# The first bias of a mixture-of-experts layer: added on TensorE by a selector of 128 rows for full blocks, on VectorE for half blocks

## The chip, the cores and the metric

One core of a Trainium2 chip runs one decoder layer for 1024 tokens of width 1024 in a single launch. The metric is the device time of that launch in microseconds, median of the runs.

## The reference

A token mixer, then a mixture of 32 experts of which each token takes four. Only the expert step matters here:

```python
def clamped_swiglu_expert(xb, w1, b1, w2, b2):
    hgu = xb @ w1 + b1
    g, u = jnp.split(hgu, 2, axis=-1)
    g = jnp.minimum(g, SWIGLU_LIMIT)
    u = jnp.clip(u, -SWIGLU_LIMIT, SWIGLU_LIMIT)
    return ((u + 1.0) * (g * jax.nn.sigmoid(SWIGLU_ALPHA * g))) @ w2 + b2
```

The limit is 7, alpha is 1.702; w1 is 1024 x 2048 for each expert, w2 is 1024 x 1024, everything in float32. The result is weighted by the router's weight and added to the token's row.

## The kernel before

Everything runs in fp32r pairs: a value is split into a rounded high part and the rest, and a product is hi*hi + lo*hi + hi*lo. The **mixer** and the router come first. The router's part ends with tables in SBUF: `pass_tab` says for each pass which expert it takes and how many blocks it has (`nb`), `tab` which tokens. `place(t)` on GpSimd (L705) scatters them into `slot_d`, four scatters for each of eight token tiles.

The **expert loop** then makes a pass for each 192 tokens of an expert. A pass with `nb == 2` has a full block of 128 tokens and a half block of up to 64; with `nb == 1` it has the full block only. `nb == 1` passes are called singles below. Each pass goes through 12 units of weights of 1 MB (4 k-tiles of 128 rows by 512 columns), v = 0 to 11: 0 to 7 are w1, in four chunks `ch` of 512 columns (g, u, g, u), two units each; 8 to 11 are w2. A unit goes its way over four engines:

- SyncE's queue loads unit w into `rawA` or `rawB` (six buffers) once `lo` of the unit six before is done (L599, `w_unit`). Behind units 11, 13, 15 and 17 (counted over the pass and into the next) it loads a chunk of the next expert's first bias, broadcast to 128 partitions, into `b1s` (`b1_chunk`, L603).
- ScalarE copies raw to `whi` (`hi`, L1043) when TensorE has freed the slot, that is four units later.
- VectorE subtracts, `wlo` = raw - whi (`lo`, L1600), three units ahead of TensorE.
- TensorE multiplies (`products`, L2048 to 2050 for the full block, three products per k-tile; L2045 and 2046 for the half block, two). Chunk ch goes into PSUM bank 2*(ch%2), half blocks into the next one.

Between the two layers, for i = 0 (chunks 0 and 1) and i = 1 (chunks 2 and 3): VectorE adds the bias (`bias`, L1635, reads PSUM) and clamps g (L1661); ScalarE takes Tanh of it (`th`, L1144); VectorE makes (th+1)*g (L1666), adds the bias to u and clamps it (L1673), and makes H = (u+1)*g into `u_sb` (L1677). Silu is written as a tanh, the factor 0.5 sits in the router's weights. TensorE transposes H (`hidden_transpose`, L2064, behind units 5 and 8), ScalarE copies it to `HTh` (L1149), VectorE makes `HTl` (L1682), and units 8 and 9 (10 and 11) need the pair of i = 0 (1). The half block's two halves lie on partitions 0 to 63 and 64 to 127 and are added by way of `fold`.

The order on each engine is written out by hand, by v. VectorE: v = 2 bias and clamp of g, lo(5); v = 3 (th+1)*g, lo(6); v = 4 bias, clamp of u and H, lo(7); v = 5 lo(8); v = 6 bias and clamp of g, lo(9); v = 7 (th+1)*g, HTl(0), lo(10); v = 8 bias, clamp and H(1), lo(11); v = 9 HTl(1), lo(12); v = 10 `x_lo` of the next pass, lo(13); v = 11 its half block, lo(14). ScalarE likewise, with hi(v+3), th at v = 2 and 6, HTh at 7 and 9, the next x at 8, the outputs `y_out` at 11 and at the end. TensorE transposes the next pass's tokens `xg` behind units 7 and 10 (L2024, L2018). GpSimd gathers the next tokens and scatters the outputs into `acc_d` with an add. Semaphores named e_ count in each pass by the same amount whatever nb is, `at(i, blk)` being the count that a step waits for.

## Time and profile before

| | us |
|---|---|
| median of 3 runs | 2433.64 (2432.37 to 2439.34) |
| the profiled execution, its device time | 2431.24 |
| its span in the trace | 2429.5 |

| engine | busy, us | share |
|---|---|---|
| PE (TensorE products) | 2132.5 | 88% |
| PEld (weight loads, beside PE) | 1685.9 | 69% |
| DVE (VectorE) | 1860.9 | 77% |
| ACT (ScalarE) | 1295.8 | 53% |
| POOL (GpSimd) | 457.4 | 19% |

The mean granted clock of TensorE is 0.932 over the span; DMA moved 629 MB, 259 GB/s in the mean. The chain that ended last is of little use here: no engine or line holds more than 2% of it, since every engine waits for every other in turn. What is needed is the work of single passes: windows cut at the passes' starts, and each engine's timeline in one of them. A product is shown with its whole way through the array, so a busy PE means that products follow each other, and the distance of their starts is what one costs.

### The profile page before, as it was taken

What the parts mean: (1) busy time and instruction counts of PE and PEld (TensorE: products, weight loads), DVE (VectorE), ACT (ScalarE), POOL (GpSimd) and SP (SyncE); (2) the same over time, 40 slices, a digit from 0 to 9 for tenths busy, and PEclk for the clock granted to TensorE, in tenths of its full rate; (3) what the DMA queues carried; (4) which work ended last, traced back from release to release, by engine and by line L of the source; (5) the groups of instructions that cost most, each with busy time, mean ns of one, the idle gap of its engine ahead of it and who ended that gap; (6) DMA issues with size and microseconds to landing.
All of it is one profiled execution on the core that took longest, in us unless ns stands there. A gap on an engine that the chain in (4) does not pass through costs nothing. (4 is left out here: it accounts for less than half of the span.)

```text
span 2429.5 us, 33062 instructions
## 1 busy us (share of the span) xinstructions
PE 2132.5 (88%) x9378; PEld 1685.9 (69%) x9379; DVE 1860.9 (77%) x1893; ACT 1295.8 (53%) x1248; POOL 457.4 (19%) x374
## 2 busy tenths in 40 slices
PE   5879887973899899999999899899989999999980
PEld 2756556762677777787787788778868777888770
DVE  4576725564779787988888987987898898888895
ACT  2335323223556665656655655665565666555761
POOL 1000001025111222112312211321121312121313
PEclk8989888955899999999999999999999999999995
DMA  8223322257779898978987987998799998987997
GB/s 263 89 70 112 117 84 67 92 177 271 263 255 343 276 334 279 345 255 288 330 292 260 340 296 256 344 359 280 256 339 330 309 352 280 300 264 248 311 370 264
DMA packets 321005, 629.07 MB, mean 259 GB/s; under 512 B 26132, under 2 KB 37140, under 8 KB 320968
## 3 DMA queue, kind: packets, MB, share of 16 engines
q1 hardware_dynamic: 303128, 577.37, 68.8%
q0 software_dynamic: 15520, 47.01, 8.1%
q10 hardware_dynamic: 2320, 4.21, 0.5%
q8 instruction: 21, 0.34, 0.1%
q14 instruction: 16, 0.13, 0.0%
HBM read 587.16 MB, written 41.37 MB: 259 GB/s over the span
## 5 line engine op out<-in xcount | busy, mean ns | idle before, releaser
L1600 DVE TENSOR_TENSOR wlo<-rawB,whi 128x2048 fp32r<-128x2048 f32 x216 | 492.0, 2287 | 134.4 <-ACT whi L1043 134.3
L1600 DVE TENSOR_TENSOR wlo<-rawA,whi 128x2048 fp32r<-128x2048 f32 x219 | 498.7, 2287 | 86.3 <-ACT whi L1043 86.3
L2048 PE MATMUL bank<-whi,xTh 128*128 128x512 f32 x1152 | 459.9, 399 | 17.0 <-DVE wlo L1600 9.2
L1043 ACT ACTIVATE whi<-rawB 128x2048 fp32r<-128x2048 f32 x216 | 408.9, 1913 | 116.9 <-ACTq L1133 34.2
L1043 ACT ACTIVATE whi<-rawA 128x2048 fp32r<-128x2048 f32 x219 | 415.2, 1910 | 99.9 <-PE bank L2046 85.3
L2050 PE MATMUL bank<-whi,xTl 128*128 128x512 f32 x1152 | 452.6, 393 | 0.0
L2049 PE MATMUL bank<-wlo,xTh 128*128 128x512 f32 x1152 | 450.9, 391 | 0.0
L456 POOL DMA_INDIRECT acc_d<-y_sb,idx_s x52 | 97.8, 1882 | 1248.9 <-ACT y_sb L1174 1164.5
L2048 PE MATMUL bank<-whi,HTh 128*128 128x512 f32 x576 | 239.3, 415 | 42.0 <-DVE HTl L1682 42.0
L2048 PEld LDWEIGHTS bank<-whi,xTh 128*128 128x128 f32 x1152 | 216.9, 188 | 73.2 <-DVE wlo L1600 13.5
L2050 PEld LDWEIGHTS bank<-whi,xTl 128*128 128x128 f32 x1152 | 216.8, 188 | 49.9
L2049 PEld LDWEIGHTS bank<-wlo,xTh 128*128 128x128 f32 x1152 | 217.1, 188 | 45.1
L2050 PE MATMUL bank<-whi,HTl 128*128 128x512 f32 x576 | 231.1, 401 | 0.0
L2049 PE MATMUL bank<-wlo,HTh 128*128 128x512 f32 x576 | 229.7, 399 | 0.0
L2046 PE MATMUL bank<-wlo,xTb 128*128 128x512 f32 x512 | 200.1, 391 | 0.0
L2045 PE MATMUL bank<-whi,xTb 128*128 128x512 f32 x512 | 200.1, 391 | 0.0
L2048 PEld LDWEIGHTS bank<-whi,HTh 128*128 128x128 f32 x576 | 110.9, 193 | 69.1 <-issue 46.2
L1117 ACT ACTIVATE fold<-bank 64x512 f32<-64x512 f32 x96 | 57.2, 596 | 181.7 <-PE bank L2046 181.5
L2050 PEld LDWEIGHTS bank<-whi,HTl 128*128 128x128 f32 x576 | 111.0, 193 | 25.5
L2049 PEld LDWEIGHTS bank<-wlo,HTh 128*128 128x128 f32 x576 | 111.5, 194 | 21.7
L1777 PE MATMUL bank<-hTh,whi 128*128 128x512 f32 x224 | 97.1, 434 | 29.7 <-DVE wlo L1248 17.0
L1144 ACT ACTIVATE th<-g_sb 128x512 f32<-128x512 f32 x104 | 63.0, 625 | 111.8 <-DVE g_sb L1661 111.6
(291 smaller groups left out, 3290.1 us busy)
## 6 DMA issues: line engine op xcount, KB each, us to landing
rawA<-in_expert_w_dram SPq DMA_DIRECT2D x219, 1024.0 KB, 7.5
rawB<-in_expert_w_dram SPq DMA_DIRECT2D x219, 1024.0 KB, 8.4
b1s<-in_expert_b_dram SPq DMA_DIRECT2D x148, 256.0 KB, 7.8
rawA<-in_w_ada_dram SPq DMA_DIRECT2D x24, 1024.0 KB, 5.3
rawA<-in_w_in_dram SPq DMA_DIRECT2D x8, 512.0 KB, 6.3
rawA<-in_w_out_dram SPq DMA_DIRECT2D x4, 1024.0 KB, 6.1
T<-in_x_dram SPq DMA_DIRECT2D x16, 256.0 KB, 2.7
x_d<-T SPq DMA_DIRECT2D x16, 256.0 KB, 2.0
```

The source lines that it names most:

```text
L456: pool.indirect_dma_start(acc_d, bass.IndirectOffsetOnAxis(ap=idx_s[0:n, blk:blk + 1], axis=0), y_sb[0:n, blk, :], None, compute_op=ALU.ad ...
L1043: A(unit_hi(v), src, ACT.Copy).then_inc(e_hi, 1)
L1117: A(fold[:, n % 2, :], bk[bank][HB:P, :], ACT.Copy).then_inc(e_fold, 1)
L1144: A(th[0:n, blk, :], g_sb[0:n, blk, :], ACT.Tanh, scale=ALPHA / 2).then_inc(e_th, inc)
L1600: V.tensor_tensor(unit_lo(v), (rawA if v % 6 < 3 else rawB)[:, v % 3, :], unit_hi(v).bitcast(f32), ALU.subtract).then_inc(e_lo, 1)
L1777: mm(dst, ah, bh, start=i == 0, stop=False)
L2045: mm(dst, ab[:, k0 + k, :], wh, start=first, stop=False)
L2046: last = mm(dst, ab[:, k0 + k, :], wl, start=False, stop=done)
L2048: mm(dst, ah[:, k0 + k, :], wh, start=first, stop=False)
L2049: mm(dst, ah[:, k0 + k, :], wl, start=False, stop=False)
L2050: last = mm(dst, al[:, k0 + k, :], wh, start=False, stop=done)
```

## The change

For a full block the first bias is no longer added by VectorE. `b1S` holds the biases of all 32 experts on partitions 0 to 31 as high part and on 32 to 63 as low part, zeros below. `selT` has a column for each pass with ones in the two rows of its expert; GpSimd copies the pass's column to `selc` once the last w1 chunk of the pass before is done. TensorE multiplies with that column, broadcast to 128 columns, as the stationary operand: one more product of 512 columns behind the first of each chunk. Half blocks keep the add on VectorE; `b1s` is now loaded to 64 partitions and only for a next pass that has a half block. VectorE clamps straight from PSUM. ScalarE takes Silu of alpha*g in place of Tanh, (th+1)*g goes, and the router's weights are scaled by 1/alpha in place of 0.5. The order on ScalarE and VectorE changes: HTh(0) comes ahead of th(1) at v = 6, HTh(1) behind hi(11) at v = 8; HTl(0) comes at v = 6 ahead of lo(9); lo(10), HTl(1) and lo(11) follow H(1) at v = 8. Ahead of the loop come two loads of b1 (256 KB each), a memset, a copy and a subtraction for `b1S`, one product and one compare for `selT`, and a small Silu; `place` on GpSimd starts behind the memset, which waits for all eight tiles of h2.

```diff
@@ sync
-                eng.dma_start(b1s[:, ch, :], b1[0, ds(e, 1), col:col + BANK].to_broadcast([P, BANK]))\
+                eng.dma_start(b1s[0:HB, ch, :], b1[0, ds(e, 1), col:col + BANK].to_broadcast([HB, BANK]))\
...
+            for a in range(2):
+                eng.dma_start(b1r[E * a:E * a + E, :], b1[0]).then_inc(s_b1, 16)
...
                                     eng.wait_ge(e_t, 8 * p + 2 * ch + 2)
-                                    b1_chunk(en, ch)
+                                    eng.sem_inc(e_row, 1)
+                                    with eng.If(nbn == 2):
+                                        b1_chunk(en, ch)
+                                    with eng.If(nbn < 2):
+                                        eng.sem_inc(e_b1[ch % 2], 16)
@@ gpsimd
             pool.memset(zt[:, :], 0.0).then_inc(s_rc, 1)
+            pool.wait_ge(s_g, TT)
+            pool.wait_ge(s_rc, ZEROED)
+            pool.memset(b1r[2 * E:P, :], 0.0).then_inc(s_b1, 16)
             for t in range(TT):
                 place(t)
...
             pool.wait_ge(s_pt, 1)
+            pool.wait_ge(s_sel, 1)
+            pool.tensor_copy(selc[:, 0:1], selT[:, 0:1]).then_inc(e_sel, 1)
...
+                            pool.wait_ge(e_main, 8 * p + 8)
+                            pool.tensor_copy(selc[:, 0:1], selT[:, ds(p + 1, 1)]).then_inc(e_sel, 1)
@@ scalar
+                    act.wait_ge(s_b1, 48)
+                    A(b1S[:, :], b1r[:, :], ACT.Copy).then_inc(s_b1h, 1)
                     for v in range(3):
                         hi(0, v)
...
+            A(tiny[:, 1:2], mhalf[:, 0:1], ACT.Silu).then_inc(e_tiny, 1)
...
                         hi(p, v + 3)
+                        if v == 6:
+                            hidden_high(0)
                         i = (v - 2) // 4
                         for blk in blocks:
                             n = rows_of(blk)
-                            act.wait_ge(e_g, 4 * p + at(i, blk))
-                            A(th[0:n, blk, :], g_sb[0:n, blk, :], ACT.Tanh, scale=ALPHA / 2).then_inc(e_th, inc)
+                            act.wait_ge(e_t, 8 * p + at(2 * i, blk))
+                            A(th[0:n, blk, :], g_sb[0:n, blk, :], ACT.Silu, scale=ALPHA).then_inc(e_th, inc)
                         continue
-                    if v in (7, 9):
...
                     if v == 8:
                         x_hi(p + 1, 0)
+                        hi(p, v + 3)
+                        hidden_high(1)
+                        continue
@@ vector
+            dve.wait_ge(s_b1h, 1)
+            V.tensor_tensor(b1S[E:2 * E, :], b1r[E:2 * E, :], b1S[E:2 * E, :].bitcast(f32), ALU.subtract)\
+             .then_inc(s_b1l, 1)
...
+            V.tensor_scalar(selT[:, :], bk[0][:, 0:P], pcol[:, 4:5], None, ALU.is_equal).then_inc(s_sel, 1)
...
                     if blk == 0:
                         dve.wait_ge(e_main, 8 * p + at(ch, blk))
-                        dve.wait_ge(e_b1[ch % 2], 32 * p + 16 * (ch // 2 + 1))
-                        V.tensor_tensor(dst, bk[2 * (ch % 2)][:, :], b1s[:, ch, :], ALU.add).then_inc(e_t, inc)
+                        src = bk[2 * (ch % 2)][:, :]
...
+                    if ch % 2:
+                        V.tensor_scalar(dst, src, LIMIT, -LIMIT, ALU.min, ALU.max).then_inc(e_t, inc)
+                    else:
+                        V.tensor_scalar(dst, src, LIMIT, None, ALU.min).then_inc(e_t, inc)
...
-                    if v in (3, 7):
-                        for blk in blocks:
-                            n = rows_of(blk)
-                            dve.wait_ge(e_th, 4 * p + at(i, blk))
-                            V.scalar_tensor_tensor(g_sb[0:n, blk, :], th[0:n, blk, :], 1.0, g_sb[0:n, blk, :],
-                                                   ALU.add, ALU.mult).then_inc(e_gs, inc)
...
+                            V.scalar_tensor_tensor(u_sb[0:n, blk, :], u_sb[0:n, blk, :], 1.0, th[0:n, blk, :],
                                                    ALU.add, ALU.mult).then_inc(e_H, inc)
...
-                    if v in (7, 9):
...
+                    if v == 6:
+                        hidden_low(0)
...
+                    if v == 7:
+                        continue
+                    if v == 8:
+                        lo(p, 10)
+                        hidden_low(1)
                     lo(p, v + 3)
@@ tensor
+                def bias(dst, ch, sel):
+
+                    col = (ch % 2) * FF + (ch // 2) * BANK
+                    mm(dst, sel, b1S[:, col:col + BANK], start=False, stop=False)
...
                             mm(dst, ah[:, k0 + k, :], wh, start=first, stop=False)
+                            if first and v < 8:
+                                bias(dst, ch, selc[:, 0:1].to_broadcast([P, P]))
...
                     if v == 0:
                         pe.wait_ge(e_xtl, 4 * p + 4)
+                        pe.wait_ge(e_sel, p + 1)
```

## Rows read from the trace of the kernel before

**Rows 1.** Windows by pass; columns: busy us (count), PEclk, DMA share, GB/s; last row: the loop.

```profile
1454.80:1512.80 58.00, 58.00 (x266) 47.40 (x266) 47.16 (x49) 33.50 (x32) 8.58 (x7) 1.00 0.78 258
1512.80:1554.20 41.40, 35.79 (x161) 28.30 (x160) 35.86 (x29) 27.54 (x22) 12.73 (x7) 1.00 0.93 314
1554.20:1592.90 38.70, 35.56 (x162) 28.55 (x161) 35.87 (x29) 26.76 (x21) 9.76 (x7) 1.00 1.04 356
1592.90:1635.90 43.00, 38.86 (x170) 31.05 (x168) 36.89 (x31) 27.44 (x22) 10.80 (x7) 0.92 1.05 348
...
614.70:2370.40 1755.70, 1669.44 (x7552) 1345.33 (x7552) 1486.15 (x1344) 1080.60 (x926) 362.49 (x246) 0.99 0.91 303
```

**Rows 2.** Groups of instructions over the span, shapes apart; and the tile ccol.

```profile
L2048 PE MATMUL bank<-whi,xTh 128*128 128x512 f32 x1152 | 459.9, 399 | 17.0 <-DVE wlo L1600 9.2 <-issue 7.8
...
L2045 PE MATMUL bank<-whi,xTb 128*128 128x512 f32 x512 | 200.1, 391 | 0.0
...
L1666 DVE SCALAR_TENSOR_TENSOR g_sb<-th,g_sb 128x512 f32<-128x512 f32 x72 | 49.2, 683 | 0.0
L1635 DVE TENSOR_TENSOR g_sb<-bank,b1s 128x512 f32<-128x512 f32 x72 | 49.1, 683 | 0.0
...
L1144 ACT ACTIVATE th<-g_sb 128x512 f32<-128x512 f32 x72 | 45.1, 626 | 102.9 <-DVE g_sb L1661 102.8
...
L1661 DVE TENSOR_SCALAR g_sb<-g_sb 128x512 f32<-128x512 f32 x72 | 31.4, 436 | 5.5
...
L1750 PEld LDWEIGHTS bank<-rawA,ccol x32: 185/190/338, 12.6 to 45.6; 128*128 128x128 f32 x32
```

**Rows 3.** Timeline of DVE: start, us, what; passes from 1512.8 and 1554.2.

```profile
1519.79 4.49 DVE L1600 TENSOR_TENSOR wlo<-rawB,whi 128x2048 fp32r<-128x2048 f32 x2 [4.48 <-ACT whi L1043]
...
1558.41 4.52 DVE L1600 TENSOR_TENSOR wlo<-rawB,whi 128x2048 fp32r<-128x2048 f32 x2 [1.78 <-ACT whi L1043]
1562.86 0.68 DVE L1635 TENSOR_TENSOR g_sb<-bank,b1s 128x512 f32<-128x512 f32 x1
...
1563.99 2.29 DVE L1600 TENSOR_TENSOR wlo<-rawB,whi 128x2048 fp32r<-128x2048 f32 x1
```

**Rows 4.** Timeline of PE in the pass from 1554.2: two products, 21 steps apart.

```profile
1572.02 0.39 PE L2050 MATMUL bank<-whi,xTl 128*128 128x512 f32 x1
...
1576.86 0.40 PE L2050 MATMUL bank<-whi,xTl 128*128 128x512 f32 x1
```

**Rows 5.** Timeline of ACT in the passes from 1554.2 and 1592.9.

```profile
1556.46 5.54 ACT L1043 ACTIVATE whi<-rawB 128x2048 fp32r<-128x2048 f32 x3 [1.32 <-ACTq L1133]
...
1615.08 1.93 ACT L1043 ACTIVATE whi<-rawB 128x2048 fp32r<-128x2048 f32 x1 [4.07 <-DMA rawB<-in_expert_w_dram]
```

**Rows 6.** Waits, 800 to 2350 us: us in total, times, longest.

```profile
PE bank L2048 <- DVE HTl L1682: 36.0, 17, 2.9
...
PE bank L2064 <- DVE u_sb L1677: 29.1, 25, 1.7
...
DVE HTl L1682 <- ACT HTh L1149: 6.3, 15, 0.8
```

**Rows 7.** Windows of 4 us with a gather and scatter, and without.

```profile
1562.00:1566.00 4.00, 4.00 (x19) 3.25 (x18) 3.89 (x4) 1.83 (x3) 3.70 (x2) 1.00 1.05 275
...
1578.00:1582.00 4.00, 2.04 (x10) 1.61 (x9) 4.00 (x4) 4.00 (x4) 0.00 (x0) 1.00 1.06 388
```

**Rows 8.** Timelines of POOL and PE ahead of the loop.

```profile
533.53 1.27 POOL L710 DMA_INDIRECT slot_d<-yT  x1 [33.52 <-DVE yT L1541]
...
576.33 0.96 POOL L710 DMA_INDIRECT slot_d<-yT  x1 [0.30 <-issue]
...
585.62 1.01 POOL L725 DMA_INDIRECT xg<-h_d,idx_g  x1 [0.28 <-POOL idx_g L732]
...
598.53 0.98 POOL L740 DMA_INDIRECT spare_d<-tab  x1 [9.34 <-DMA spare_d<-tab]
...
605.22 1.97 PE L2024 MATMUL bank<-ident,xg 128*128 128x128 f32 x8 [4.10 <-ACT acc L1075]
```

More of the change, by code:

```diff
@@ L220, in decoder_kernel @@
         tab = sb("tab", [P, NCOL, 2], i32, back)
+        selT = sb("selT", [P, P], f32r, back)
+        selc = sb("selc", [P, 2], f32r, back)
+        b1S = sb("b1S", [P, 2 * FF], f32r, back)
         mid = Space(held.at)
@@ L225, in decoder_kernel @@
         OH = sb("OH", [P, TT * TOPK, E], f32, mid)
+        b1r = sb("b1r", [P, 2 * FF], f32, mid)
         over = Space(BROWS_AT)
@@ L341, in decoder_kernel @@
         e_b1 = [sem("e_b10"), sem("e_b11")]
+        s_b1 = sem("s_b1")
+        s_b1h = sem("s_b1h")
+        s_b1l = sem("s_b1l")
+        s_sel = sem("s_sel")
+        e_sel = sem("e_sel")
+        e_bias = sem("e_bias")
+        e_row = sem("e_row")
         e_main = sem("e_main")
         e_t = sem("e_t")
-        e_g = sem("e_g")
-        e_u = sem("e_u")
         e_th = sem("e_th")
-        e_gs = sem("e_gs")
+        e_tiny = sem("e_tiny")
         e_H = sem("e_H")
@@ L1099, in _ @@
                     act.wait_ge(s_o, 6 * TT)
+                    act.wait_ge(s_tp2, 2 * TT)
+                    for i in range(2):
+                        act.wait_ge(s_h2d[i], 16 * (TT // 2))
+                    act.wait_ge(s_b1, 48)
+                    A(b1S[:, :], b1r[:, :], ACT.Copy).then_inc(s_b1h, 1)
                     for v in range(3):
@@ L1130, in body, with hidden_high @@
                 blocks = range(nb)
+                def hidden_high(i):
+                    act.wait_ge(e_htp, 4 * p + at(i, 0))
+                    A(HTh[:, 4 * i:4 * i + 4, :], bk[6][:, :].rearrange("p (k s) -> p k s", s=P),
+                      ACT.Copy).then_inc(e_hth, inc)
+                    if nb == 2:
+                        act.wait_ge(e_htp, 4 * p + at(i, 1))
+                        A(HTb[:, 4 * i:4 * i + 4, 0:HB],
+                          bk[7][:, 256 * i:256 * i + 256].rearrange("p (k s) -> p k s", s=HB),
+                          ACT.Copy).then_inc(e_hth, inc)
                 if nb == 1:
@@ L1593, in _ @@
             V.tensor_scalar(pcol[:, 2:3], pcol[:, 2:3], float(2 * PER * E), None, ALU.add).then_inc(s_pcol, 1)
+            link(V.tensor_scalar(pcol[:, 4:5], pid, float(E), float(-E), ALU.is_ge, ALU.mult))
+            link(V.tensor_tensor(pcol[:, 4:5], pcol[:, 4:5], pid, ALU.add))
+            dve.wait_ge(s_b1h, 1)
+            V.tensor_tensor(b1S[E:2 * E, :], b1r[E:2 * E, :], b1S[E:2 * E, :].bitcast(f32), ALU.subtract)\
+             .then_inc(s_b1l, 1)
             dve.wait_ge(s_prow, 1)
@@ L1596, in _ @@
              .then_inc(s_pt, 1)
+            dve.wait_ge(s_tp2, 2 * TT)
+            for i in range(2):
+                dve.wait_ge(s_h2d[i], 16 * (TT // 2))
+            V.tensor_scalar(selT[:, :], bk[0][:, 0:P], pcol[:, 4:5], None, ALU.is_equal).then_inc(s_sel, 1)
             def lo(p, v):
@@ L1627, in body, with clamp @@
                 blocks = range(nb)
-                def bias(ch, blk):
+                def clamp(ch, blk):
                     dst = (u_sb if ch % 2 else g_sb)[0:rows_of(blk), blk, :]
@@ L1639, in bias @@
                         dve.wait_ge(e_fsum, 6 * p + 6 + ch + 1)
-                        V.tensor_tensor(dst, dst, b1s[0:HB, ch, :], ALU.add).then_inc(e_t, inc)
-                    dve.wait_ge(e_t, 8 * p + at(ch, blk))
+                        src = dst
+                    if blk:
+                        dve.wait_ge(e_b1[ch % 2], 32 * p + 16 * (ch // 2 + 1))
+                        V.tensor_tensor(dst, src, b1s[0:rows_of(blk), ch, :], ALU.add).then_inc(e_bias, 1)
+                        dve.wait_ge(e_bias, 4 * p + ch + 1)
+                        src = dst
+                    if ch % 2:
+                        V.tensor_scalar(dst, src, LIMIT, -LIMIT, ALU.min, ALU.max).then_inc(e_t, inc)
+                    else:
+                        V.tensor_scalar(dst, src, LIMIT, None, ALU.min).then_inc(e_t, inc)
                 def y_sum(ch):
@@ L1648, in y_sum, with hidden_low @@
                                     fold[:, ch, :], ALU.add).then_inc(e_fsum, 1)
+                def hidden_low(i):
+                    dve.wait_ge(e_hth, 4 * p + at(i, 0))
+                    V.tensor_tensor(HTl[:, 4 * i:4 * i + 4, :], bk[6][:, :].rearrange("p (k s) -> p k s", s=P),
+                                    HTh[:, 4 * i:4 * i + 4, :].bitcast(f32), ALU.subtract).then_inc(e_htl, inc)
+                    if nb == 2:
+                        dve.wait_ge(e_hth, 4 * p + at(i, 1))
+                        V.tensor_tensor(HTb[:, 4 * i:4 * i + 4, HB:P],
+                                        bk[7][:, 256 * i:256 * i + 256].rearrange("p (k s) -> p k s", s=HB),
+                                        HTb[:, 4 * i:4 * i + 4, 0:HB].bitcast(f32), ALU.subtract)\
+                            .then_inc(e_htl, inc)
                 if nb == 1:
@@ L1658, in body @@
                                 dve.wait_ge(e_H, 4 * p + at(0, blk))
-                            bias(2 * i, blk)
-                            g = g_sb[0:rows_of(blk), blk, :]
-                            V.tensor_scalar(g, g, LIMIT, None, ALU.min).then_inc(e_g, inc)
-                    if v in (3, 7):
-                        for blk in blocks:
-                            n = rows_of(blk)
-                            dve.wait_ge(e_th, 4 * p + at(i, blk))
-                            V.scalar_tensor_tensor(g_sb[0:n, blk, :], th[0:n, blk, :], 1.0, g_sb[0:n, blk, :],
-                                                   ALU.add, ALU.mult).then_inc(e_gs, inc)
+                            clamp(2 * i, blk)
                     if v in (4, 8):
@@ L2003, in _ @@
                     for n in range(3):
-                        last = mm(bk[1][0:1, P * n:P * n + P], pcol[:, n:n + 1], ident[:, :], start=True, stop=True)
+                        mm(bk[1][0:1, P * n:P * n + P], pcol[:, n:n + 1], ident[:, :], start=True, stop=True)
+                    last = mm(bk[0][:, 0:P], pcol[:, 0:1].to_broadcast([P, P]), ident[:, :], start=True, stop=True)
                     last.then_inc(s_prow, 1)
```

37 lines of the change are left out of this document (10 added, 27 removed).

## The prediction

> **What bounds the kernel now.** The page's busy shares (PE 88%, DVE 77%, ACT 53%) are averages over two kinds of pass, so I first cut the expert loop into passes. In the timeline of PE a pass starts where the first xTh product follows the last HT product. The loop holds 36 passes between 614.7 and 2370.4 us: 1152 products of L2048 on xTh are 36 x 32, and 512 of L2045 on xTb are 16 x 32 [rows 2]. So 16 passes have a full and a half block (240 products of 512 columns), and 20 have a full block alone (144). The windows by pass [rows 1] show what differs.
>
> Passes with a half block take 58.0 us and a little more (mean of the 16: 58.3). PE is busy in every microsecond and DVE only 47 of 58 [rows 1]. These are bound by PE, and nothing that DVE saves shortens them.
>
> Passes with a full block alone take 38.7 to 43.0 us (mean of the 20, from the same marks: 41.2; 16 x 58.3 + 20 x 41.2 = 1757, the loop). PE's products start 0.23 us apart (21 steps between 1572.02 and 1576.86, [rows 4]), so 144 need 33.1 us, and with transposes PE has about 35.5 us of work [rows 1]. DVE has 36 to 37 us of it and starts late: the last y_sb of ACT keeps its queue until after the pass has begun, whi of unit 3 starts 2.3 us in (1556.46), and wlo follows at 1558.41, +4.2 us [rows 3, 5]. From there DVE runs all but without a gap: 35.9 of the pass's 38.7 us [rows 1]. PE waits for it at two places: the transposes of u_sb, and HTl before unit 8; over 800 to 2350 us these waits are 29.1 and 36.0 us [rows 6]. Third, DMA is full in these passes, at a share of 1.04 to 1.05, where 1.05 is what it shows when it moves 388 GB/s [rows 1, 7], and in pass 1592.9 a whi waits 4.07 us for its weights [rows 5].
>
> **The change, part by part.**
>
> PE: one more product per full block and chunk: 4 x 36 = 144. The weight load with a broadcast column already exists at L1750: 190 ns median [rows 2], less than the 230 ns from product to product, behind which it hides. So each costs 0.23 us, 0.92 us per pass. In the 16 PE-bound passes that is all on the path: +14.7 us. In the others it is paid only once PE is the bound.
>
> DVE, per full block: four adds of 683 ns with b1s go (L1635, 72 on g_sb and as many on u_sb), two products (th+1)g go (L1666, 683 ns), four clamps stay [rows 2]. The clamps now read PSUM; today they read SBUF at 436 ns. The add of the same shape that reads PSUM is the nearest row, 683 ns, and the far bound is 436; I take 683. Start to start, add and clamp take 1.13 us together today (the add's start at 1562.86 to wlo at 1563.99) [rows 3]; afterwards the clamp alone some 0.6. With two times 0.6 for L1666: 4 x 0.53 + 2 x 0.6 = 3.3 us per pass, 4.3 with clamps at 436 ns. The Trainium skill (VectorE: DVE Perf Modes, section Why PSUM operands drop a tier) says that an fp32 operation with a PSUM operand runs at one element per cycle, where SBUF alone allows two; that speaks for the dearer clamp, and by the cheaper one the 20 passes would give up to 20 us more. Rows 2 show the 436 ns from SBUF, none from PSUM.
>
> ACT: Silu for Tanh, same shape, 626 ns [rows 2]. Bounds: nothing saved, since ACT then only waits longer for DVE (102.9 us of idle stand before these 72), and twice the row, most of which that same idle hides (1.4 us each). I take no difference. HTh moves: the first from behind th(1) to ahead of it, the second from unit 9 to directly behind hi(11), ahead of hi(12). DVE's HTl(0) now stands ahead of lo(9), HTl(1) behind lo(10) and ahead of lo(11). What queues behind these new waits are lo(9) and lo(11); PE wants them one and two units later.
>
> DMA: each b1s issue is 256 KB. A weight unit of 1024 KB takes 1.049 MB / 387 GB/s = 2.7 us, so a b1s takes 0.68 and the four of a pass 2.7; all go where the next pass has no half block, half of them (64 rows) elsewhere. The new branches on SP's queue come ahead of later weight issues; SP waits for lo there anyway.
>
> **A pass with a full block alone, by hand**, from its start, lo 2.2 us apart as in rows 3. lo(3) still starts at +4.2. lo(6) ends at 4.2 + 4 x 2.2 + 0.6 = 13.6, clamp and H(0) at 15.1. PE ends unit 5 at 6 x 2.76 + 3 x 0.23 = 17.3: the wait at the transposes is gone. Units 6 and 7 and eight xg transposes bring PE to 24.6. DVE: lo(7), lo(8) 19.5, clamp and HTl(0) 20.7: the second wait is gone as well. clamp(3) now waits for PE (unit 7, 23.5), H(1) 25.0, PE ends unit 8 at 27.4. lo(10) ends 27.2, then DVE stands for HTh(1) until 28.5: this is the new wait. HTl(1) 29.2, lo(11) 31.4; PE wants it at 33.4. PE ends at 36.3, its own sum (148 x 0.23 + 2.2 of transposes). DVE's lo(12), xTl and lo(13) end at 37.0, so lo(13) falls into the next pass, where it is due at +3.0. So PE becomes the bound here too, DVE little behind.
>
> Four kinds, before and after. After a half-block pass lo(3) starts at +7.0 instead of +4.2 (1519.79 in the pass from 1512.8) [rows 3], since y_sb of the half block is late, which stays: 7 such passes with another single behind, 41.4 [rows 1] to 37.2. Between two singles: 2 passes, 38.7 to 36.4. Ahead of a half-block pass the xTb step, behind lo(13), holds the next start: 29.2 + 3 x 2.2 + 1.2 + 0.65 = 37.7; 5 passes of 40.7 to 37.9 and the one of 43.0 to 38.9. Between two half-block passes: 3 passes, 42.6 to 39.0. First and last pass: 2 us each. Sum: 29.4 + 4.6 + 14.0 + 4.1 + 10.8 + 4 = 66.9 us saved.
>
> **Ahead of the loop.** place() on POOL started at 533.53 and now waits for the last h2 store's source and a memset of b1r, to about 544.5; 32 scatters at 1.27 us then end near 585 instead of 577.3 [rows 8]. The cover: xg was asked for at 585.62 and PE was busy for ACT's acc copies until 605.22 [rows 8], so later gathers, landing near 602 to 605, just fit. e_sel for pass 0 comes behind the two spare_d scatters (the second at 598.53 [rows 8]), each taking some 10 us to land, and some 4 us later than now: near 612, where the loop starts at 614.7. ACT gets b1S, about 1.9 us like a whi, ahead of its acc copies, and a table load. I take +3 us, bounds 0 and +10.
>
> **Sum.** -66.9 + 14.7 + 3 = -49 us. As DMA is nearly full I take back 3: -46. The profiled execution took 2431.2 us (span 2429.5), so 2385; the median of the runs lies 2.4 above it: **2388 us**.
>
> **Rivals.** (a) DMA becomes the bound. In a 4 us window with gather and scatter-add in flight, the share is full but only 275 GB/s move [rows 7], so a single pass asks for 32.5 (weights) + 2.7 (b1s) + about 2.7 for their bytes + 3 for that loss = 40.9 us before, and 38.2 to 39.5 after. Against it: after a half-block pass (share 0.78, [rows 1]) six raw buffers are full, and singles come two or three in a row. If it holds everywhere, the 20 passes save 1.7 us each: -34 + 14.7 + 3: 2417. (b) Slower: DVE's new wait at HTl(0) or HTl(1). DVE stands there for transposes and HTh, with lo(9) and lo(11) behind. By my schedule it stands 1.3 us where PE needs nothing for 2. It decides when it costs more than 3.3 - 0.9 = 2.4 us per single pass; at 3.5, the passes get 1.1 longer: +22 + 14.7 + 3: 2473, less if it strikes only some: 2441 to 2475. Before, HTl waited for HTh only 6.3 us in all, 15 times [rows 6], since DVE came late; that cover goes. (c) All waits vanish, clamps are cheap and the start costs nothing: 20 x (41.2 - 36.4) = 96: -96 + 14.7: 2352. (d) Silu's table is reloaded in each pass: half hidden in th's wait, about 0.8 us for each of 20: 2404. The Trainium skill (ScalarE: Activation LUTs, section Table sets: the hidden batching unit) says that cheap functions such as copy are in every set, by which Copy and Silu alternate without a load; no run here shows Silu yet. That it changes nothing, because the products are skipped, is excluded: the clamps no longer have the bias.
>
> **Chances.** Forecast 0.56 (2374 to 2404 by itself), (a) 0.17, (b) 0.10, (c) 0.09, (d) 0.08. Range 2364 to 2432: its ends leave out most of (b) and (c). A measurement tells 0.3%, 7 us. Faster by more than that: all but (b) and the slow end of (a): 0.84; same 0.07; slower 0.09.
>
> **What would show it.** Right: half-block passes near 59.2 with PE still full; singles 36 to 38 with PE near its full share; PE's waits for u_sb and HTl gone; clamp on bank about 0.68 us; loop start by 620 us. Wrong: whi waiting for rawA or rawB by more than 60 us in sum (a); HTl waiting for HTh over 2 us a time with PE idle at wlo (b); ACT_TABLE_LOAD inside the loop (d); half-block passes longer than 60 us, if the new product costs more than 0.23.

## The result

After the change the median is 2412.96 us (2410.68 to 2414.08, four runs) against 2434.1 for the kernel before beside it: ratio 0.9908, 95% interval 0.9891 to 0.9926. It is faster, by 21 us, where 46 were forecast. The profiled execution took 2413.84 us with a span of 2412.0.

The first view is again that of windows by pass, as in [rows 1]: two singles in a row, a half-block pass, the loop.

```profile
1311.10:1348.20 37.10, 36.37 (x166) 29.23 (x165) 31.86 (x23) 27.66 (x22) 13.20 (x8) 1.00 0.97 331
1348.20:1390.80 42.60, 38.67 (x174) 30.88 (x173) 36.63 (x25) 27.54 (x22) 12.85 (x8) 0.96 1.02 299
1450.40:1509.20 58.80, 58.80 (x270) 48.17 (x269) 43.30 (x41) 33.36 (x32) 10.72 (x8) 1.00 0.71 232
617.90:2351.40 1733.50, 1692.87 (x7696) 1370.81 (x7696) 1361.97 (x1094) 1081.78 (x926) 391.56 (x286) 0.99 0.89 290
```

The single behind a half-block pass (first row) takes 37.1 us and PE is busy 36.4 of them. The next one (second row) takes 42.6, and its DMA share is 1.02 although only 299 GB/s move. The same cut for all passes gives this table (mean us; "cut" is the last column of the experiments below, with the scatter-add reduced):

| kind of pass | count | before | forecast | after | after, cut | before, cut |
|---|---|---|---|---|---|---|
| single, behind half-block, ahead of single | 7 | 41.5 | 37.2 | 37.1 | 37.0 | 41.5 |
| single between half-block passes | 3 | 42.6 | 39.0 | 39.5 | 39.3 | 42.6 |
| single between singles | 2 | 38.7 | 36.4 | 37.2 | 35.7 | 38.6 |
| single behind single, ahead of half-block | 6 | 41.1 | 38.1 | 42.0 | 38.4 | 40.3 |
| first, last pass | 1, 1 | 40.6, 40.2 | 38.6, 38.2 | 41.4, 40.1 | 40.8, 35.9 | 40.4, 38.8 |
| all singles, sum | 20 | 823.3 | 756.4 | 786.3 | 754.9 | 816.8 |
| half-block passes, sum | 16 | 932.4 | 947.1 | 947.2 | 947.5 | 932.4 |

In the fourth row 38.1 is the forecast's 5 x 37.9 and 38.9, over six. The singles gave 37.0 us instead of 66.9; the half-block passes took 14.8, the start 3.2. These three make -19.0; 1.5 us come behind the loop, and -17.5 is the difference of the two spans (2429.5 and 2412.0).

The groups, shapes apart, as in [rows 2]:

```profile
L1708 DVE TENSOR_TENSOR HTl<-bank,HTh 128x512 fp32r<-128x512 f32 x72 | 49.7, 690 | 54.6 <-ACT HTh L1165 54.5
...
L1694 DVE TENSOR_SCALAR u_sb<-bank 128x512 f32<-128x512 f32 x72 | 49.4, 686 | 37.0 <-PE bank L2113 37.0
L1696 DVE TENSOR_SCALAR g_sb<-bank 128x512 f32<-128x512 f32 x72 | 49.2, 684 | 0.0
...
L1188 ACT ACTIVATE th<-g_sb 128x512 f32<-128x512 f32 x72 | 45.2, 628 | 58.7 <-DVE g_sb L1696 58.7
L2127 PE MATMUL bank<-ident,u_sb 128*128 128x128 f32 x288 | 44.2, 276 | 6.3 <-DVE u_sb L1736 6.3
```

The clamps from PSUM take 684 to 686 ns, as taken; Silu takes 628 where Tanh took 626; the idle time ahead of the transposes of u_sb is 6.3 us. The waits between 800 and 2350 us, as in [rows 6]:

```profile
DVE HTl L1708 <- ACT HTh L1165: 50.9, 44, 3.3
ACT whi L1067 <- DMA rawA<-in_expert_w_dram: 50.7, 29, 4.3
...
ACT whi L1067 <- DMA rawB<-in_expert_w_dram: 36.1, 20, 3.7
...
PEld bank L2074 <- issue: 19.0, 14, 2.4
...
PE bank L2074 <- DVE xTl L1665: 13.7, 8, 2.0
...
PE bank L2109 <- DVE HTl L1708: 9.3, 10, 2.3
```

PE's wait for HTl fell from 36.0 to 9.3 us. In its place ACT now stands 86.8 us for weights (before: 6.3 and 25.7). The same pass from 1348.2, first on ACT, then on DVE, then on PE (start, us, what, idle before):

```profile
1364.69 1.92 ACT L1067 ACTIVATE whi<-rawA 128x2048 fp32r<-128x2048 f32 x1 [2.88 <-DMA rawA<-in_expert_w_dram]
1369.11 1.92 ACT L1067 ACTIVATE whi<-rawB 128x2048 fp32r<-128x2048 f32 x1 [2.51 <-DMA rawB<-in_expert_w_dram]
1370.94 0.57 ACT L1165 ACTIVATE HTh<-bank 128x512 fp32r<-128x512 f32 x1
```

```profile
1371.61 0.69 DVE L1708 TENSOR_TENSOR HTl<-bank,HTh 128x512 fp32r<-128x512 f32 x1 [2.08 <-ACT HTh L1165]
...
1384.90 1.28 DVE L1665 TENSOR_TENSOR xTl<-bank,xTh 128x512 fp32r<-128x512 f32 x2
```

```profile
1383.34 0.40 PE L2113 MATMUL bank<-whi,HTl 128*128 128x512 f32 x1
1385.73 0.83 PE L2074 MATMUL bank<-ident,xg 64*128 64x64 f32 x8 [2.00 <-DVE xTl L1665]
1386.49 0.79 PE L2109 MATMUL bank<-whi,HTh 128*128 128x512 f32 x1
1387.09 0.63 PE L2112 MATMUL bank<-wlo,HTh 128*128 128x512 f32 x1
1387.51 0.63 PE L2113 MATMUL bank<-whi,HTl 128*128 128x512 f32 x1
...
1389.59 0.40 PE L2112 MATMUL bank<-wlo,HTh 128*128 128x512 f32 x1
1389.82 0.39 PE L2113 MATMUL bank<-whi,HTl 128*128 128x512 f32 x1
```

A late load holds hi(8), the next one hi(9); HTh(0) stands behind hi(9) on ACT, and DVE, which saved 3 us of work, spends 2.08 of them waiting for HTh. xTl comes 36.7 us into the pass (before, in the pass from 1355.0, 36.0 us), so PE stands 2.0 us ahead of the half block's xg transposes, and the products behind that come 0.42 to 0.43 us apart instead of 0.23. From product to transpose, a gap of 1.6 to 2.4 us appears at this place in all six passes of the kind. In three of the six, 5 to 7 slow products follow it; in two (from 854.3 and from 1918.9) the same 2.0 us of idle time are followed by none, at a granted clock of 1.00; in the sixth, 7 slow products stand behind an earlier wait for HTl.

The first pass, from 617.9, has such a gap as well (1.9 us), although no copy of ScalarE waits for weights in it. VectorE and TensorE near its end:

```profile
648.43 0.69 DVE L1708 TENSOR_TENSOR HTl<-bank,HTh 128x512 fp32r<-128x512 f32 x1 [1.36 <-ACT HTh L1165]
```

```profile
654.27 0.68 PE L2074 MATMUL bank<-ident,xg 64*128 64x64 f32 x8 [1.50 <-DVE xTl L1665]
```

### The profile page after: what moved, and what is told of

Its sections match the earlier page's. It is cut to its first block and busy times, and to the rows that moved or that the text cites. A ratio compares the mean times of both kernels' runs of the same rounds, so it can differ in the third digit from the quotient of the medians.

```text
span 2412.0 us, 33562 instructions
## 1 busy us (share of the span) xinstructions
PE 2158.8 (90%) x9524; PEld 1713.3 (71%) x9525; DVE 1743.2 (72%) x1649; ACT 1300.2 (54%) x1251; POOL 488.2 (20%) x412
## 3 DMA queue, kind: packets, MB, share of 16 engines
q10 hardware_dynamic: 2320, 4.21, 0.5%
## 5 line engine op out<-in xcount | busy, mean ns | idle before, releaser
L1067 ACT ACTIVATE whi<-rawB 128x2048 fp32r<-128x2048 f32 x216 | 409.7, 1915 | 135.3 <-DMA rawB<-in_expert_w_dram 36.1
L465 POOL DMA_INDIRECT acc_d<-y_sb,idx_s x52 | 108.7, 2090 | 665.9 <-ACT y_sb L1211 617.8
L2109 PEld LDWEIGHTS bank<-whi,HTh 128*128 128x128 f32 x576 | 110.3, 192 | 35.6 <-issue 12.7
L797 POOL CAST selc<-selT 128x1 fp32r x36 | 17.0, 471 | 525.4 <-PE bank L2107 375.0
```

What stands on the lines that cost most here:

```text
L465: pool.indirect_dma_start(acc_d, bass.IndirectOffsetOnAxis(ap=idx_s[0:n, blk:blk + 1], axis=0), y_sb[0:n, blk, :], None, compute_op=ALU.ad ...
L797: pool.tensor_copy(selc[:, 0:1], selT[:, ds(p + 1, 1)]).then_inc(e_sel, 1)
L1067: A(unit_hi(v), src, ACT.Copy).then_inc(e_hi, 1)
L2109: mm(dst, ah[:, k0 + k, :], wh, start=first, stop=False)
```

## The experiments

Ratios are to the kernel before on the same chip, with their 95% interval; a mean of a kind is from the profiled run. "The six" are the singles behind a single and ahead of a half-block pass, 42.0 us in the changed kernel. One profile gives this mean only roughly: two of the kernels below that differ ahead of the loop alone have 42.0 and 40.7. A difference of 1.3 us in it says little by itself; 3 us and more do.

**The bias loads.** The changed kernel's b1s loads go to 64 partitions. Three edits, each of the changed kernel alone: load to all 128; load none in the loop; load both halves by 64.

```diff
@@ e1_full_rows: b1_chunk
-                eng.dma_start(b1s[0:HB, ch, :], b1[0, ds(e, 1), col:col + BANK].to_broadcast([HB, BANK]))\
+                eng.dma_start(b1s[:, ch, :], b1[0, ds(e, 1), col:col + BANK].to_broadcast([P, BANK]))\
@@ e3_no_b1s: SyncE's loop
-                                    with eng.If(nbn == 2):
-                                        b1_chunk(en, ch)
-                                    with eng.If(nbn < 2):
-                                        eng.sem_inc(e_b1[ch % 2], 16)
+                                    eng.sem_inc(e_b1[ch % 2], 16)
@@ e5_two_halves: b1_chunk, behind the load
+                eng.dma_start(b1s[HB:P, ch, :], b1[0, ds(e, 1), col:col + BANK].to_broadcast([HB, BANK]))\
+                   .then_inc(e_extra, 16)
```

> The changed kernel, but b1s is loaded to 128 partitions instead of 64, still only ahead of a half-block pass. Theory: after the change the singles ahead of a half-block pass (42.0 us, 37.9 forecast) wait for weights because a load to 64 partitions disturbs the weight packets for about 2 us each, which one to 128 partitions did not do. Then these six passes fall to 39.5 or less, the half-block passes stay at 59.2, and the kernel takes 2395 to 2403 us. Rival: the gathers and the weights alone fill DMA, bytes are what counts: then twice the b1s bytes make it the same or slower, 2413 to 2418 us.

> The changed kernel without any load of b1s inside the loop; half blocks add the first expert's bias, so this part of the result is left wrong. It is the floor of what b1s can cost. Theory (loads to 64 partitions are dear): the singles ahead of a half-block pass reach 38 us, the kernel 2385 to 2395 us. Rival (DMA is full by weights and gathers): they stay above 41 us and the kernel above 2405 us.

> The changed kernel with each b1s load issued as two, to partitions 0 to 63 and to 64 to 127; nobody reads the second. Same bytes as the load to 128 partitions in one. If the height of 64 partitions is what is dear, the cost doubles: six singles ahead of a half-block pass at 45 us or more, the kernel at 2430 to 2450 us. If only bytes count it is like the run with 128 partitions.

Measured: 0.9889 (0.9872 to 0.9905), 0.9892 (0.9875 to 0.9908), 0.9917 (0.99 to 0.9934). The six: 42.0, 41.4, 42.1. All three intervals overlap the change's own. Without any bias load in the loop the six still take 41.4 us, so these loads are not what makes them long.

**The start.** The first run's kernel with selc's first copy ahead of the two spare_d scatters.

```diff
@@ gpsimd, ahead of the loop
             gather(1)
+            pool.wait_ge(s_sel, 1)
+            pool.tensor_copy(selc[:, 0:1], selT[:, 0:1]).then_inc(e_sel, 1)
 
             for i in range(2):
...
-            pool.wait_ge(s_sel, 1)
-            pool.tensor_copy(selc[:, 0:1], selT[:, 0:1]).then_inc(e_sel, 1)
```

> As the run with b1s on 128 partitions, and GpSimd copies the first pass's selector ahead of the two spare scatters instead of behind them. In the changed kernel the loop starts at 617.9 us instead of 614.7 and TensorE waits for selc there. Theory: the loop starts at 615 us or before, 3 us less than the run with 128 partitions alone. Rival: another step of the start is as late, and nothing is gained.

Measured: 0.9897 (0.988 to 0.9914); the loop starts at 623.6 us, later than the 617.9 of the changed kernel. The right one to compare with is the first run (e1_full_rows), whose loop starts at 620.5. The wait of 7.7 us for selc is gone, but PE's transposes of the first tokens, waiting for the gather, began at 612.8 us (609.1 in the first run, 606.5 in the changed kernel), and the products still waited 7.1 us behind them. Nothing is gained there, and what else holds the start stays open. The start also differs between profiles: 617.4 to 623.0 us in the ten of the changed kernel and its edits that leave all ahead of the loop as it is, 614.7 to 617.9 in the four of the kernel before.

**The order on ScalarE and VectorE.** x_lo of the next pass ahead of lo(12) on VectorE; HTh(0) ahead of hi(9) on ScalarE; both and b1s to 128 partitions; and the old order of HTh and HTl in the changed kernel.

```diff
@@ e6_xlo_early: vector
-                    if v == 10:
+                    if v == 9:
                         x_lo(p + 1, 0)
@@ e7_hth_first: scalar
-                        hi(p, v + 3)
                         if v == 6:
                             hidden_high(0)
+                        hi(p, v + 3)
@@ e9_old_order: scalar, and HTl in the same way on vector
-                        if v == 6:
-                            hidden_high(0)
...
+                    if v in (7, 9):
+                        hidden_high(0 if v == 7 else 1)
```

> The changed kernel with xTl of the next pass made by VectorE at v = 9, ahead of lo(12), instead of at v = 10 behind it. Theory: in every single ahead of a half-block pass TensorE waits 1.6 to 2.4 us with the second xg transpose until xTl has freed the bank, and VectorE comes no earlier than before because it stands for HTh. Then that wait falls below 0.6 us, the singles ahead of a half-block pass take 38.5 to 40 instead of 42.0 (after a single) and 37.8 instead of 39.5 (after a half-block pass), the kernel 2390 to 2397 us. Rival (DMA sets these passes, the wait only shows its slack): the passes stay above 41 us, the kernel above 2405.

> The changed kernel with HTh(0) copied by ScalarE ahead of hi(9) instead of behind it. Theory: hi(9) waits for weights from DMA and holds HTh(0) back, and with it HTl(0) and lo(9) on VectorE. Then VectorE's wait for HTh falls from 51 to 30 us or less, and the singles after a single get 1 us shorter: kernel 2400 to 2407 us. Rival: VectorE only waits somewhere else; no difference beyond 3 us.

> Both moves and the load of b1s to 128 partitions in one. If they add: 2380 to 2390 us. If DMA is the floor of the singles: not under 2395.

> The changed kernel with HTh and HTl back at their old places (v = 7 and 9) and lo(10) behind HTl(0), all else as changed. If the new order is what brings VectorE to stand for HTh (51 us), this is as fast or faster: 2400 to 2412 us, with that wait under 15 us. If the new order is what lets HTl be in time, TensorE's wait for HTl returns to 20 us or more and the kernel takes 2420 or more.

| | ratio | the six | behind half-block, ahead of single |
|---|---|---|---|
| x_lo early | 0.9892 (0.987 to 0.9914) | 41.1 | 37.1 |
| HTh(0) first | 0.9906 (0.9881 to 0.993) | 42.6 | 37.1 |
| both, b1s to 128 | 0.9887 (0.9866 to 0.9908) | 41.1 | 37.1 |
| old order | 0.9917 (0.9895 to 0.9938) | 40.7 | 39.3 |

HTh(0) first halved the wait of HTl for HTh (50.9 to 25.9 us) and gave nothing. x_lo early removed the 2 us gap and the slow products behind it, and a gap of 2.0 to 2.3 us from product to product appeared at the end of the same passes, in three of them with slow products behind it. The old order costs 2.1 us in each of the seven passes where DMA is ahead, and in the six it is no worse. So the new order pays where weights are there; in the six something else ends last, and moving steps only moves the gap.

In the first pass the new order costs. With the old one it takes 38.6 us, as forecast, and with the new one 40.2 to 41.7 in all fourteen profiles of the changed kernel and its edits that were taken with it. The gap ahead of the half block's xg transposes is not there with the old order (xTl comes 34.3 us into the pass, not 35.5).

**The bytes.** Inside the loop, each weight unit is fetched only by half, in the changed kernel and in the one before; and only two of the twelve units by half in the changed one.

```diff
@@ w_unit (third kernel: part and v in (3, 9))
+                if part and True:
+                    dst, src = dst[:, 0:2, :], src[:, 0:2, :]
                 eng.dma_start(dst, src).then_inc(e_raw[v % 6], 16)
```

> The changed kernel, but inside the expert loop each weight unit is fetched only by half: its first two k-tiles of four, 512 KB in place of 1024; the other half of the buffer keeps the weights of an earlier unit. All products, copies and subtractions stay, so the time is that of the same work with half the weight bytes (this part of the computation is wrong in the output). Question: do the weight loads hold the singles ahead of a half-block pass at 42.0 us? Theory DMA: whi's waits for rawA and rawB (87 us in all in the changed kernel) are what makes them long. Then these waits vanish, those six passes fall from 42.0 to 38 or 39, the first and the last fall by 1 to 2 each, and the loop gets 25 to 32 us shorter than in the changed kernel: about 2385 us. Theory order: the order of the steps on VectorE and ScalarE holds them, and the waits for rawA and rawB only fill time that is lost anyway. Then they stay within 1 us of 42, and the time is 2405 to 2413.

> The kernel before with the same cut: inside the loop each weight unit is fetched only by half (the output is wrong by that), all else stays. It says what the kernel before costs without the limit of the weight loads, and so what the change alone is worth on the other engines. Theory DMA: singles of the kernel before are bound by VectorE, as forecast, with DMA close behind: half the bytes bring them from a mean of 41.2 to 40 or 41, the time to 2405 to 2430, and the changed kernel with the same cut is 30 to 45 us faster than this one, near the forecast gain of 46. Theory order: this kernel gains under 5 us, and the gap between the two cut kernels stays near the 21 us that the uncut ones show.

> The changed kernel with only two of a pass's twelve weight units (3 and 9) fetched by half, 11 MB in place of 12 for each pass, about 2.7 us of full DMA (the output is wrong by that). Theory DMA: a single that follows another asks for more than its own length, so each byte taken away shortens it: singles ahead of a half-block pass fall by 2 to 2.7 us, from 42.0 to 39.3 to 40, and the loop by 12 to 18 us: about 2397 us. Theory order: no difference over 0.5 us in any kind of pass, 2411 to 2414 us.

Measured: 2387.3 us, 0.981 (0.9794 to 0.9826); 2426.7, 0.9972 (0.9961 to 0.9984); 2406.9, 0.9899 (0.9883 to 0.9916). With half the bytes the change is worth 39 us, and the six take 39.0. In the pass that answers to the one from 1348.2 the share falls to 0.82 and the clock is full:

```profile
1342.20:1381.80 39.60, 37.02 (x174) 29.68 (x172) 35.89 (x25) 28.26 (x23) 14.46 (x8) 1.00 0.82 205
```

So the weights' loads do hold these passes. The third run, though, did not come out as that theory had it: with one MB less the six stay at 42.0 and ACT's waits for weights only fall from 86.8 to 73.6 us, while the singles between singles fall to 35.7 and the last pass to 36.3. The bytes of the weights are not all of it.

**The gather and the scatter-add.** The changed kernel with 16 rows instead of 128 and 64 in each gather, and in each scatter-add; and the kernel before with the latter.

```diff
@@ e15_gather16: gpsimd's loop
-                            gather(0)
+                            gather(0, 16)
                             with pool.If(nbn == 2):
-                                gather(1)
+                                gather(1, 16)
@@ e16_scatter16 and e18_before_scatter16: scatter
-            n = rows_of(blk)
+            n = 16
```

> The changed kernel, but inside the loop each gather fetches only 16 tokens' rows, in place of 128 and 64 (the others keep old values, so the output is wrong by that). The gather's 0.8 MB and its time at the head of the pass go; weights, scatter-add and all engine work stay. Theory gather: the gather's packets slow the weight loads beside them; without them singles ahead of a half-block pass fall from 42.0 to 39 or 40, and the time to 2390 to 2400. Theory weights alone: 0.8 MB less is 2 us of full DMA, and as with one MB less the six passes stay within 0.5 us of 42; the time is 2403 to 2409, as with that cut.

> The changed kernel, but each scatter-add of outputs adds only 16 rows, in place of 128 or 64 (most of the output is wrong by that). Its packets, the start of the pass's slow stretch, go; the gather and the weights stay. Theory scatter-add: its read and write in memory is what slows the weights; singles ahead of a half-block pass fall from 42.0 to 39 or 40, the time to 2390 to 2400. Theory gather: they stay at 41 or more, since the gather comes later in the same stretch, and the time is 2403 to 2410. In both cases first and last pass get shorter.

> The kernel before with each scatter-add cut to 16 rows (most of the output is wrong by that), the control for the changed kernel with the same cut, which took 2384.8 us. Theory: the kernel before is held by VectorE in its singles, so it gains little from freer DMA, as with half the weight bytes (7 us): 2422 to 2430, and the change alone is then worth 37 to 45 us, near the forecast of 46. Rival: the scatter-add costs both kernels the same 28 us; then this run comes to 2400 to 2408, and the change stays worth some 20.

| | time, us | ratio | the six | all singles |
|---|---|---|---|---|
| changed, gather cut | 2397.3 | 0.9843 (0.9826 to 0.9859) | 40.7 | 772.4 |
| changed, scatter-add cut | 2384.8 | 0.9794 (0.9778 to 0.9811) | 38.4 | 754.9 |
| before, scatter-add cut | 2424.8 | 0.9963 (0.9949 to 0.9978) | 40.3 | 816.8 |

The scatter-add's cut takes the six down by 3.6 us, the gather's by 1.3, which is no more than profiles differ by; in the time the gather counts too, since 0.9843 (0.9826 to 0.9859) lies below the changed kernel's 0.9891 to 0.9926. Both move the same rows. With the scatter-add cut the changed kernel comes to 2384.8 us, near the forecast of 2388, and the kernel before gains only 8. The cut does not work by way of GpSimd: in the pass shown below the next gather is issued 9.6 us after the pass's start with it, and 9.5 without. Weight loads, issue to landing, with the scatter-add whole and cut (both over the whole execution):

```profile
rawA<-in_expert_w_dram SPq DMA_DIRECT2D x219, 1024.0 KB, 8.9
rawB<-in_expert_w_dram SPq DMA_DIRECT2D x219, 1024.0 KB, 9.1
```

```profile
rawA<-in_expert_w_dram SPq DMA_DIRECT2D x219, 1024.0 KB, 7.3
rawB<-in_expert_w_dram SPq DMA_DIRECT2D x219, 1024.0 KB, 7.3
```

And ACT's waits for them with it cut, 800 to 2350 us:

```profile
ACT whi L1067 <- DMA rawA<-in_expert_w_dram: 8.2, 9, 1.4
ACT whi L1067 <- DMA rawB<-in_expert_w_dram: 5.0, 8, 1.2
```

13.2 us instead of 86.8. The DMA queues show where it goes: q0 is GpSimd's queue, q1 holds the weights (packets, MB, share of 16 engines; first whole, from 640 to 2350 us, then cut, from 640 to 2320).

```profile
q1 hardware_dynamic: 228171, 451.41, 78.3%
q0 software_dynamic: 13808, 44.88, 10.9%
```

```profile
q1 hardware_dynamic: 228727, 452.48, 79.1%
q0 software_dynamic: 9120, 25.67, 4.9%
```

The weights' packets took 1339 and 1329 us of all 16 engines, nearly the same. Those of GpSimd took 186 and 82: the 19.2 MB that went cost 104 us, near 3 us a pass, where the weights' rate (451.41 MB in 1339 us, 337 GB/s) would give 57. So most of what the cut gave back is the scatter-add's own time on the DMA engines. Windows of 4 us, 8 to 12 us into the same pass, with the scatter-add whole, then cut:

```profile
1356.00:1360.00 4.00, 4.00 (x19) 3.30 (x18) 3.66 (x3) 2.45 (x4) 3.18 (x2) 1.00 1.05 270
```

```profile
1352.60:1356.60 4.00, 4.00 (x19) 3.25 (x18) 3.63 (x4) 2.59 (x3) 3.19 (x2) 1.00 1.04 383
```

The share is full in both; 270 GB/s move in the one and 383 in the other. This pair of windows is the widest apart: four us later it is 296 against 227 (share 1.05 and 0.97), and over the pass's first 24 us the means are 281 and 302 GB/s.

**One step of GpSimd moved.** In a single, a scatter of 128 rows of 8 bytes to spare_d stands in for the half block's output. In the timeline of POOL in the changed kernel it comes behind the scatter-add, with the next gather behind it:

```profile
1349.92 3.22 POOL L465 DMA_INDIRECT acc_d<-y_sb,idx_s  x1 [12.55 <-ACT y_sb L1211]
1353.45 2.08 POOL L811 DMA_INDIRECT spare_d<-wcur,idx_s  x1 [0.30 <-issue]
1355.54 1.37 POOL L780 COPY idx_g<-tab 128x2 uint32 x1
1357.72 2.81 POOL L744 DMA_INDIRECT xg<-h_d,idx_g  x1 [0.82 <-POOL idx_g L780]
...
1365.28 0.78 POOL L794 COPY idx_s<-tab 128x2 uint32 x1 [2.16 <-DMA spare_d<-wcur,idx_s]
```

```diff
@@ gpsimd's loop, behind the copy of wcur
+                            with pool.If(nb == 1):
+                                pool.wait_ge(e_w, 2 * p + 2)
+                                pool.sem_inc(e_go, 1)
+                                pool.indirect_dma_start(spare_d, bass.IndirectOffsetOnAxis(ap=idx_s[:, 1:2], axis=0),
+                                                        wcur[:, :], None).then_inc(e_scat, 16)
...
                             scatter(pool, 0)
-                            pool.indirect_dma_start(spare_d, bass.IndirectOffsetOnAxis(ap=idx_s[:, 1:2], axis=0),
-                                                    wcur[:, :], None).then_inc(e_scat, 16)
```

> The changed kernel, computing all, with one step of GpSimd moved: the scatter of 128 rows of 8 bytes to spare_d, which each single makes in place of the half block's output, goes out in the middle of the pass, when its indices are there, and no longer behind the scatter-add at the pass's end, where the next gather stands behind it. In the trace of the changed kernel it takes GpSimd 2.1 us there and another 2.2 us of waiting for its landing later. If the late gather is what holds singles behind singles (TensorE waits for it by 1.0 to 2.2 us at +23.1 us in them), the gather lands 2 us earlier, that wait goes, and these passes fall from 42.0 to 40.5 or 41, the sum by 8 to 15 us: 2400 to 2406. If the weight loads alone hold them, whi only waits that much longer, and the time stays at 2411 to 2414. What could cost: the small scatter now lies in the weights' way in the middle of the pass, below 1 us.

> A version that computes all, with what the runs so far point to: b1s loaded to 128 partitions (half-block passes only), HTh(0) ahead of hi(9) on ScalarE, xTl of the next pass one step earlier on VectorE, and the small scatter moved ahead as in the run of this part alone. Without that last part the combination had a ratio of 0.9887. If the gather's delay is a cause, it now adds 5 to 10 us: ratio 0.985 to 0.987, about 2400 us. If not: 0.9885, as before.

> The kernel before, computing all, with the small scatter to spare_d moved ahead of the scatter-add, as in the changed kernel where that brought a ratio of 0.9865 instead of 0.9908. If it only helps where DMA and the gather are the limit, it brings the kernel before less than 5 us (0.998 to 1.000). If it helps both alike, 0.995 to 0.996, 2421 to 2423 us.

Measured: in the changed kernel 2401.6 us, 0.9865 (0.9849 to 0.9882); with b1s to 128 partitions, HTh(0) first and x_lo early 2394.1 us, 0.9829 (0.9813 to 0.9845); in the kernel before 0.9981 (0.9971 to 0.9991). The kernel before gains 4 us and the changed one some 10 (0.9908 to 0.9865), so this step too is worth more where DMA is late. In the first, singles between singles fell to 36.0 and the last pass to 36.7; the six only to 41.5. One of them took 43.8: it is the only one of the six that is third in a row of singles. ScalarE stands 3.50 and 4.32 us for weights there and TensorE 4.1 us for HTl. The same pass took 43.0 us in the kernel before, where it was the longest of the six, 41.8 in the changed one and 38.1 with the scatter-add cut. In the second the six take 39.9, and two of the sixteen half-block passes take 60.5 us where they took 58.8 and 58.9. This second version computes the whole result and beats both kernels; its ratio was expected at 0.985 to 0.987.

## Why the prediction was wrong

**The half-block passes: right.** +0.92 us each was forecast, 58.3 became 59.2, +14.8 us in all.

**The prices on VectorE and ScalarE: right.** The clamp from PSUM was taken at 683 ns [rows 2] and takes 684 to 686. The Trainium skill (VectorE: DVE Perf Modes, section Why PSUM operands drop a tier) says that an fp32 operation with a PSUM operand gets no faster mode; the trace bears this out, with 684 to 686 ns from PSUM where the same shape took 436 from SBUF [rows 2]. Silu costs what Tanh did (628 and 626 ns), and the loop has no table load, so rival (d) is out.

**A pass by hand: right where weights are there.** The seven singles behind a half-block pass were forecast at 37.2 and take 37.1; the three between half-block passes at 39.0 and take 39.5. Both waits of PE went as forecast. DVE's new wait for HTh, forecast at 1.3 us at one place and harmless, exists (50.9 us in all). As the bound of these passes rival (b) is out: with the scatter-add cut the wait still stands at 32.0 us and the times are those of the forecast. In the first pass its mechanism does strike, as said below.

**The failed step: "Ahead of a half-block pass ... 5 passes of 40.7 to 37.9 and the one of 43.0 to 38.9", and with it "as DMA is nearly full I take back 3".** The six take 42.0. The price taken back for DMA was mis-sized: the scatter-add alone costs the changed kernel's singles 786.3 - 754.9 = 31.4 us and those of the kernel before 823.3 - 816.8 = 6.5, a difference of 25 where 3 stood in the sum. Of the 29.9 us by which the singles missed, 5 are left: with the scatter-add cut the change is worth 816.8 - 754.9 = 61.9 of the 66.9. The profile had shown it: in two singles in a row the share was 1.04 and 1.05 [rows 1], and 275 GB/s moved beside a scatter [rows 7]. (The prediction calls DMA full in all singles; the one from 1512.8, behind a half-block pass, has 0.93 and 314 GB/s in [rows 1], and passes of this kind came out right.) Rival (a) had priced the mechanism from these rows, at 2417 us for all 20 passes. It holds, but only in those behind another single: the first in a row lives on six full buffers, and this was read as if it covered the second as well. That its 34 us for the 20 passes come near the 37.0 measured is luck: it spreads them as 1.7 us over all, where the seven gained 4.4 each and the six lost 0.9. In the second single the late weights also delay xTl by way of VectorE: it comes 36.1 to 37.4 us into the six passes, and 33.5 to 34.0 with the scatter-add cut. Where slow products follow, they add their part: 6 of them 1.2 us.

**A wait that the schedule by hand left out.** By its own numbers xTl ends at 29.2 + 2 x 2.2 + 1.2 = 34.8, and TensorE's unit 10 at 36.3 - 2.8 = 33.5, so the half block's xg transposes must stand 1.3 us. The sum has no such term. TensorE stands there 13.7 us in eight passes between 800 and 2350 us, and 10.2 with the scatter-add cut; the kernel before has no such wait. In the six it is hidden, since VectorE's xTb ends last there, as the prediction has it: 38.4 with the cut, 38.1 forecast.

**The first and the last pass: wrong, by 2.8 and 1.9 us.** The last is DMA again (35.9 with the scatter-add cut). The first stays at 40.8 with that cut and at 41.6 with half the weights' bytes, so DMA is not its cause. The new order on ScalarE and VectorE is: with the old one it takes 38.6. The new order brings a wait of VectorE for HTh (1.36 us) and one of TensorE for xTl (1.50 us, the wait just named), and in the changed kernel 8 of the pass's 15 slow products come behind that. The other 7 stand at its start, behind the wait of 7.7 us; the kernel before has 10 there. With xTl early the pass still takes 40.2 us, for the gap is then at its end.

**The start: right in size, its path not shown.** +3 us were taken and 3.2 measured; over the profiles with an unchanged start the means are 620.0 and 616.3, so 3.7. The prediction put it down to the copy of selc behind the two spare_d scatters. That copy came at 616.1 us, not near 612, and moved ahead it gained nothing, so that the size fits is in part luck.

**What stays open.** Why the six did not move with one MB less; why a scatter-add's packets take nearly twice the DMA time of as many bytes of weights; and what holds the start beside selc.

## What to carry to other kernels

Where work is taken from the engine that ends last, take the passes in their order and ask of each how many bytes it asks for, and at which rate they moved while scatters and gathers were in flight; full buffers at the start of a run of short passes cover the first, not the second or the third. Where a new order of steps removes one wait, follow the same schedule to the next engine that needs its late steps: here xTl. A DMA share of 1.0 says that the engines are taken, not that bytes move: read the GB/s beside it. To see what a change is worth by itself, cut the suspected resource in the kernel before as well as in the one after.

## What the runs showed of the hardware

Cutting each scatter-add from 128 or 64 rows of 4 KB to 16 took 19.2 MB and 104 us of full DMA time from the loop, 57 us being what the weights' 337 GB/s would give; weight loads of 1 MB then landed in 7.3 us, not 8.9 to 9.1.

At a share of 1.04 to 1.06, windows of 4 us moved from 270 to 388 GB/s. The Trainium skill (DMA: Bandwidth & Descriptors, section Where 436 GB/s comes from) gives the ports a ceiling of 435 GB/s and a core's part of HBM as about 358. By the first the 12.7 MB that the pass from 1348.2 moves (299 GB/s for 42.6 us) would take an estimated 29 us, by the second 36, and neither would be the limit. The fastest 4 us window shown moves 388 GB/s [rows 7], this pass moves 299 in the mean at a share of 1.02, and the measured rate decides.

TensorE's granted clock fell behind the gap of 2.0 us in the pass from 1348.2: 0.76 in the 4 us from 1384, with products 0.42 to 0.43 us apart, about the distance of the lower of its two levels, 1.2 GHz, against 0.23 before. It does not always fall: behind the same 2.0 us in the passes from 854.3 and 1918.9 it stayed at 1.00. With 5 slow products behind it, such a gap costs some 3 us (2.0 + 5 x 0.2, an estimate).
